# Reordering the ScalarE work inside one step of the merged recurrence and attention stage

### Which function is being tuned?

```python
xc = conv(x_lru) + conv_b                        # causal, width 4
r = sigmoid(gate_a(xc)); i = sigmoid(gate_x(xc))
log_a = -LRU_C * r * softplus(-lru_lambda)
a = exp(log_a)
b = sqrt(max(-expm1(2 * log_a), 0)) * i * xc
h = associative_scan(a1*a2, a2*b1 + b2)
y_a = h * gelu(gate)
p = softmax(q @ k_band.T / 8 + bias)             # 8 heads, own chunk and 8 before
y_b = p @ v_band
y = concat(rmsnorm(y_a), rmsnorm(y_b))           # then w_out, memory attention, PEER
```

### What was edited?

The change touches the order of ScalarE's calls within a tick. Evictions of convolution and gates now stand ahead of roots and norms; `conv_out(2q)` moves from `j == 3` to `j == 2`; `roots` moves from tick 5 to tick 6 of the period; in tick 7 the softmax row stands ahead of the gate, in the other ticks behind it. On VectorE `scaled` moves from tick 7 to tick 8. No instruction is added or taken away.

```diff
                         if 0 <= i - 3 < NU and on_act[(i - 3) % 8]:
                             turned(i - 3)
+                        if i % 8 == 7 and 0 <= i - 1 < NU:
+                            soft(i - 1)
+                        if j == 0:
+                            if 0 <= q - 1 < NP:
+                                conv_out(2 * (q - 1) + 1)
+                            if 0 <= q - 2 < NP:
+                                gate_x(2 * (q - 2) + 1)
+                                decay(2 * (q - 2) + 1)
+                        if j == 1 and 0 <= q - 1 < NP:
+                            gate_a(2 * (q - 1))
+                            decay(2 * (q - 1))
+                        if j == 2:
+                            if q < NP:
+                                conv_out(2 * q)
+                            if 0 <= q - 1 < NP:
+                                gate_x(2 * (q - 1))
+                        if j == 3 and 0 <= q - 1 < NP:
+                            gate_a(2 * (q - 1) + 1)
+                        if i % 8 != 7 and 0 <= i - 1 < NU:
+                            soft(i - 1)
+                        s = due(i, 12, 8, NTILE)
+                        if s is not None:
+                            square_y(s)
+                        n = due(i, 14, 8, NB)
+                        if n is not None:
+                            roots(n)
                         if lead:
                             ln_x(b + 1)
...
                         for k in own:
                             exp_own(k)
-                        if j == 0:
-                            if 0 <= q - 1 < NP:
-                                conv_out(2 * (q - 1) + 1)
-                            if 0 <= q - 2 < NP:
-                                gate_x(2 * (q - 2) + 1)
-                                decay(2 * (q - 2) + 1)
-                        if j == 1 and 0 <= q - 1 < NP:
-                            gate_a(2 * (q - 1))
-                            decay(2 * (q - 1))
-                        if j == 2 and 0 <= q - 1 < NP:
-                            gate_x(2 * (q - 1))
-                        if j == 3:
-                            if q < NP:
-                                conv_out(2 * q)
-                            if 0 <= q - 1 < NP:
-                                gate_a(2 * (q - 1) + 1)
-                        if 0 <= i - 1 < NU:
-                            soft(i - 1)
-                        t = due(i, 12, 8, NTILE)
-                        if t is not None:
-                            square_y(t)
-                        n = due(i, 13, 8, NB)
-                        if n is not None:
-                            roots(n)
...
                 def dve_bc():
...
-                        t = due(i, 15, 8, NTILE)
+                        t = due(i, 16, 8, NTILE)
                         if t is not None:
                             scaled(t)
```

### Where does the old version spend its time?

The page is one execution under the profiler, slowest core; times in us unless marked ns, Lnnn a source line. Parts: engine busy times, 40 slices in busy tenths (PEclk is TensorE's granted clock), DMA queues, the critical chain, the costliest instruction groups (busy, mean ns, idle before and its releaser), DMA issues.

```text
span 3388.5 us, 53084 instructions; the slowest of 8 cores (3357.4 to 3388.5 us)
## 1 busy us (share of the span) xinstructions
PE 2862.4 (84%) x15600; PEld 1367.5 (40%) x15600; DVE 2256.5 (67%) x6353; ACT 1389.0 (41%) x2385; POOL 60.4 (2%) x119
## 2 busy tenths in 40 slices
PE   6688877775887217699899999999999999999999
PEld 2343333332443004344355444455444445444444
DVE  3345877788554999667799477799477799433333
ACT  2225787876454116222255322255422245411112
POOL 0000000000000000000000000000000000000000
PEclk9897888887998557899999999999999999999999
DMA  9755676773875995667677754568655558765563
GB/s 176 136 125 111 89 100 88 100 97 90 184 153 129 155 109 147 229 166 183 202 232 254 254 185 146 180 204 278 230 186 178 166 201 271 249 223 190 186 186 131
DMA packets 186741, 584.54 MB, mean 173 GB/s; under 512 B 26720, under 2 KB 94560, under 8 KB 174560
## 3 DMA queue, kind: packets, MB, share of 16 engines
q1 hardware_dynamic: 167456, 383.92, 34.8%
q0 software_dynamic: 14400, 130.13, 25.4%
q10 hardware_dynamic: 4608, 67.11, 5.5%
HBM read 591.71 MB, written 165.68 MB: 224 GB/s over the span
## 4 chain that ended last, share of the span: by engine, by line
PE 66%; DVE 14%; issue 7%; DMA 6%; ACT 6%; DVEq 1%; ACTq 0%; SPq 0%; POOL 0%; POOLq 0%
PE ps_pO L199 23%; PE ps_pA L199 22%; PE ps_bpr L199 4%; PE ps_apr L199 4%; PE ps_pX L1526 3%; PE ps_pX L199 2%; DMA sb_ut<-ub 2%; DMA ws_d<-sb_wsp 2%; PE ps_cpO L199 2%; PE ps_cpS L199 2%; DVE sb_eq L1762 1%; DVE sb_eq L1759 1%; DMA wd_d<-sb_Wst 1%; DVE sb_eq L1755 1%; ACT sb_cP L1247 1%
## 5 line engine op out<-in xcount | busy, mean ns | idle before, releaser
L199 PE MATMUL ps_pO<-sb_vt,sb_gw 128*128 128x512 bf16 x4096 | 975.6, 382 | 32.5 <-DVE sb_gw L1844 22.3
L199 PE MATMUL ps_pA<-sb_hf,sb_ut 128*128 128x512 bf16 x4096 | 981.8, 383 | 11.6 <-DMA sb_ut<-ub 11.6
L1612 ACT ACTIVATE sb_gw<-ps_pA 128x512 bf16<-128x512 f32 x512 | 305.9, 597 | 1177.7 <-PE ps_pA L199 1177.5
L199 PEld LDWEIGHTS ps_pO<-sb_vt,sb_gw 128*128 128x128 bf16 x4096 | 397.3, 98 | 501.3 <-issue 52.0
L199 PEld LDWEIGHTS ps_pA<-sb_hf,sb_ut 128*128 128x128 bf16 x4096 | 399.7, 99 | 480.3 <-issue 32.1
L1828 DVE TENSOR_TENSOR sb_acc<-ps_pO,sb_acc 128x512 f32<-128x512 f32 x512 | 354.9, 693 | 289.3 <-PE ps_pO L199 276.2
L1844 DVE TENSOR_TENSOR sb_gw<-sb_gw,sb_wsl 128x512 bf16<-128x512 bf16 x512 | 217.0, 425 | 331.3 <-ACT sb_gw L1612 289.3
L1601 ACT ACTIVATE sb_Wst<-ps_pX 128x512 bf16<-128x512 f32 x512 | 273.7, 599 | 108.7 <-PE ps_pX L1526 97.3
L1526 PE MATMUL ps_pX<-sb_rig,sb_ohj 128*128 128x128 bf16 x2048 | 163.9, 225 | 48.5 <-ACT sb_Wst L1601 26.7
L1526 PEld LDWEIGHTS ps_pX<-sb_rig,sb_ohj 128*128 128x128 bf16 x2048 | 137.2, 100 | 108.0 <-issue 59.8
L1792 DVE TENSOR_TENSOR sb_rig<-sb_iota,sb_sl 128x2048 bf16<-128x2048 bf16 x128 | 157.7, 1232 | 15.3 <-PE ps_pX L1526 13.7
(11 more groups left out here) (230 smaller groups left out, 3222.8 us busy)
## 6 DMA issues: line engine op xcount, KB each, us to landing
sb_ut<-ub SPq DMA_DIRECT2D x256, 512.0 KB, 4.8
sb_vt<-vb SPq DMA_DIRECT2D x64, 2048.0 KB, 9.5
wd_d<-sb_Wst ACTq DMA_DIRECT2D x32, 2048.0 KB, 8.7
sb_wsl<-wd_d SPq DMA_DIRECT2D x64, 1024.0 KB, 8.4
ub<-uT POOLq DMA_DIRECT2D x16, 2048.0 KB, 27.4
vb<-ev POOLq DMA_DIRECT2D x16, 2048.0 KB, 27.3
sb_xT<-xTp POOLq DMA_DIRECT2D x12, 1024.0 KB, 10.7
sb_cxt<-xown SPq DMA_DIRECT2D x16, 512.0 KB, 8.2
```

Source lines behind the costliest of these rows:

```text
L199: m = pe.matmul(out_ap, lhsT=l, rhs=r, start=(i == 0), stop=(i == n - 1))
L1612: act.activation(out=gw[R % 2][:, i, :], in_=pA[n % 3][:], func=AF.Gelu_apprx_tanh).then_inc(S["ge"], 1)
```

### How fast was the old version?

| | |
|---|---|
| time, three runs | 3393.61, 3591.74 and 3598.23 us |
| profiled execution: its time | 3390.37 us |
| profiled execution: span of the slowest core | 3388.5 us |
| busy, whole span: PE, DVE, ACT | 2862.4, 2256.5 and 1389.0 us |
| busy in 510 to 595 us (merged stage): PE, DVE, ACT | 64.79, 67.13 and 64.59 us of 85 |
| granted PE clock there | 0.86 |

### What was predicted before the run?

A loop between ScalarE and TensorE was taken to set the merged stage's pace, 34.1 us a period; 1.8 to 2.7 us more in each of about 16 periods, 29 to 43 us, took 3390 us to 3424 us, range 3380 to 3454.

### Did it help?

Run time went up by 1.0%.

The changed kernel is 1.0% slower: the ratio to the kernel before is 1.0103, with a 95% interval of 1.007 to 1.0136. The profiled execution took 3427.96 us, against 3390.37 us before.

The account below looks back on a forecast made before the run.

Parts of the forecast that it names:

- the starting point of the sum: Whole kernel: the forecast started from the profiled execution of the kernel before, 3390 us, and added the loss in all periods.
- New idle time ahead of the roots: ScalarE, free at 525.90, must wait for tick 6's convolution, finished at 528.25: 2.3 us of new idle time.
- From the convolution of tick 6 to the next projection: Merged stage: evictions, softmax rows, 7.6 us block and handovers sum to 11.7 us, so the projection starts 1.8 us later.
- The clock term: Projection of the next period: after TensorE's longer idling it may take 3.41 us rather than 2.48, 0.9 us more.
- the way from that projection to the next convolution of tick 6: Rest of the period: the order on VectorE, which has little idle time there, stays as it was.
- order: Start of the next period's projection: about 540.0 instead of 538.18, 1.8 us later in each period.
- The strongest way to a faster kernel: Merged stage: tick 6's convolution ready earlier, ScalarE's wait gone, period 1.5 us shorter, 3366 us; no chance of its own given.

### Why the prediction had the direction, and where it missed

**The main cause.** The changed kernel is slower by 1.0% because the changed order lets ScalarE begin the roots, the norms and their table loads only after it has evicted the convolution of tick 6, while the projection of the next period still waits for the Ga eviction that stands behind them. (A period is eight ticks of the merged stage's loop, with one passage through roots and norms; Ga is one of the two gates.) With that one convolution eviction put back behind the table loads, and everything else as changed, the period of the merged stage went from 36.24 us back to 34.13 us, the 34.12 us of the kernel before. Over the 14 periods between 333.58 and 843.86 us (before: 323.30 and 798.41 us) the difference is 35.2 us, against 37.6 us between the two profiled executions. The eviction put back alone takes 29.0 of the 35.2 us away (481.2 us for the 14 periods, against 510.3 and 475.1 us). The other 6.1 us lie mostly in the first and the thirteenth of these periods, and what in the new order costs them stays open.

**Direction and size.** The forecast was slower within 2%, at 3424 us. The profiled execution took 3427.96 us and the ratio is 1.0103; the forecast from 3390 us was 1.0100. The recorded median, 3503.35 us, lies outside the range of 3380 to 3454 us. The step behind that is the starting point of the sum: it was one execution of the kernel before, 3390 us, though two of the three times then known were 3591.74 and 3598.23 us. With a fourth, 3382.4 us, the median of the kernel before is 3492.68 us, and the changed kernel's lies 10.7 us above it. The spread between executions of one kernel is several times the effect of the change, and the range left no room for it.

**New idle time ahead of the roots.** The prediction had ScalarE wait 2.3 us for the convolution of tick 6. The trace of the changed kernel has 3.38 us. The convolution ends at 512.30 us, but its eviction starts at 513.03 us, behind VectorE's product at line 942, which ends at 512.88 us: that product reads the old content of the same `xc` buffer, and the semaphore on it is one of the eviction's own waits. The prediction did not look at this second wait. It cost about half a microsecond.

**From the convolution of tick 6 to the next projection.** Forecast 11.7 us, measured 12.2 us (512.30 to 524.50), against 9.9 us before. The terms, two evictions, a softmax row, roots and norms with three table loads, another softmax row, the Ga eviction, are those of the trace. Each table load took 1.28 us, and the first root began 1.29 us after its load had begun (515.13 and 516.42 us). The Trainium skill, page "ScalarE activation tables: per-element evaluation and per-set limits", section "What a function is on this engine", gives 1283 ns between functions of different sets; the trace agrees. With the softmax row of tick 7 put back behind the gate the period fell by 0.95 us, of which TensorE's shorter wait is 0.8 us, near the 0.9 us that the prediction had set for it.

**The clock term.** The prediction held it possible that the projection takes 3.41 instead of 2.48 us. In the changed kernel, over nine periods (440 to 750 us), it took 3.57 us in seven, 3.48 and 3.31 us in the other two, each time after TensorE had idled 4.55 to 4.81 us, and the granted clock at one of them was 0.50. With twelve more products a period put into that wait, whose result nobody reads, the projection took 1.89 us at the full clock in two periods of three, and these periods took 34.7 to 34.9 us.

**The step that failed.** Beside the starting point, a step inside the sum failed: the prediction took the way from that projection to the next convolution of tick 6 as unchanged. It became 1.15 us shorter: from the end of the projection to the end of the convolution the kernel before took 21.7 us (540.66 to 562.37 us), the changed one 20.55 us (528.07 to 548.62 us). The projection of tick 4 in this stretch now runs at the full clock, in 1.89 us instead of 3.41 us. So the sum for this period is +2.27 us of order (forecast 1.8), +1.09 us of slower projection (forecast 0 to 0.9) and -1.15 us of the rest (forecast 0), +2.2 us in all. That it lies in the forecast 1.8 to 2.7 us was in part luck: two terms were too small, and the one that was left out has the other sign.

**The rivals.** The strongest way to a faster kernel in the prediction was that the wait ahead of the roots vanishes and the hidden convolution pays. The convolution is indeed hidden (it waits 0.35 us instead of 4.30 us), but the wait ahead of the roots grew, and TensorE stalls one item later, for 4.81 us. That VectorE's 3.65 us wait for the late roots is the cost was tried by moving the product that waits behind the next tick's scores: the period stayed at 36.23 us, and TensorE waited 7.89 us for the same Ga eviction. That rival fell.

**What stays open.** Tick 2's convolution eviction a step early, alone in the kernel before, made it 0.6% faster (ratio 0.9942, 0.9925 to 0.9959; period 32.15 us); 1.5 of those 2.0 us stand in the projection of tick 4, which runs at the full clock. In the changed order with tick 6's eviction put back the same edit is worth nothing (34.13 us with it and without it). Why the clock falls at that projection in one order and not in another wasn't settled.

### What carries over to other kernels?

When buffers are shared in turn, moving an eviction ahead of a long stretch can merely move the wait to the item that takes the next buffer, as it did here: write down which eviction each item waits for, and see which of them is the last behind the stretch. An engine that works in a fixed order should not be made to wait for a result just before its longest uninterruptible stretch; put the eviction that is not ready yet behind it. Check every semaphore that a moved call waits on, readers of its output buffer included, and not only the data that it needs.

### What did the runs show of the hardware that was not expected?

Three kernels whose loops go through different waits have the same period to 0.02 us: 34.12 us (kernel before), 34.13 us (changed, with both convolution evictions put back) and 34.13 us (changed, with only that of tick 6 put back). They differ in where TensorE's clock falls: in the first the projections at the start of the period (tick 8) and of tick 4 take 2.5 and 3.4 us, in the other two 3.57 and 1.89 us, so that 1.5 us won at one place go along with 1.0 us lost at the other. Eight products of a projection take 1.89 us at the full clock and 3.57 us at the lower one. In a loop of this kind a wait of half a microsecond more or less can go along with 1.5 us of difference in the matrix products behind it (1.72 us of wait and 3.41 us, 1.22 us and 1.89 us). Whether the clock is what sets the common period was not tested.

Twelve products put into TensorE's idle stretch, 1.07 us into the wait, did not hold the clock. In the wait looked at they ran at 0.50 of it at first, and in the nine periods they took 4.2 to 5.3 us. In two periods of three the clock was back in time for the projection, in the third they outlasted the wait.
